# Splitting the 576-column float32 products as 512 + 64 instead of 288 + 288

## The chip, the core and the metric

The kernel runs on one core of one Trainium2 chip. The time is the device time of one execution in microseconds (us), as the median of three runs. The core has a matmul engine (TensorE, PE in the profile; its weight loads are listed as PEld), VectorE (DVE), ScalarE (ACT), GpSimd (POOL) and a queue for transfers (SyncE, SP). Matmul results land in PSUM, a buffer of 4096 float32 columns on 128 partitions here, which the kernel treats as eight banks of 512 columns. One matmul instruction fills at most 512 columns, all in one bank.

## The reference, cut to what matters

One inference step of two layers on two batches of tokens: a prompt of 512 tokens and 8 decode sequences of 8 tokens. Layer 0 mixes tokens with an RWKV-7 recurrence, layer 1 with a Conformer convolution; after each comes a gated ConvFFN. All is float32.

```python
def _trunk(x, ...):                        # run on the prompt, then on the decode tokens
    for i in range(DEPTH):
        h = _rmsnorm(x, norm_gain[i, 0])
        if i % 2 == 0:
            m = rwkv7_time_mix(h, ...)     # h @ wr, wk, wv; small low-rank products; scan; @ wo
        else:
            m = conformer_conv(h, ...)     # h @ w_in (1024 -> 2048), GLU, width-31 conv, LN, @ w_out
        x = x + _rmsnorm(m, norm_gain[i, 1])
        h = _rmsnorm(x, norm_gain[i, 2])
        f = conv_ffn(h, ...)               # (silu(g) * u) @ w_out, width-3 conv on h @ w_in
        x = x + _rmsnorm(f, norm_gain[i, 3])

def _rmsnorm(x, g):
    return x * rsqrt(mean(x * x, axis=-1) + 1e-6) * g
```

The model width is 1024.

## The kernel before

Prompt and decode tokens are worked on together: T = 512 + 64 = 576 columns, features on the partitions, so an activation is KT = 8 blocks of 128 features x 576 tokens. SEQ is 512, HALF is T // 2 = 288.

A "tile" of the program is one result in PSUM with a number t. `tset(t)` gives it one of four sets of two banks (1024 columns), so tile t may start once tile t - 4 was read out. TensorE counts finished tiles in the semaphore `tile_full`, the engine that reads a tile out counts in `tile_read`; ScalarE reads most tiles, VectorE those of the stage `pz` and of the FFNs.

Since 576 columns do not fit in one bank, `product` (L452 to L465) writes each term of a product as two matmuls with the same stationary operand: columns 0 to 287 into the first bank of the set, columns 288 to 575 into the second, each at the start of its bank. Below, such two matmuls are called a pair. Each float32 matmul stands in the trace as two records, each with a weight load of its own, so a pair is four records; the FFN matmuls (`parts`, L709 to L719), whose operands were split by hand into rounded float32 parts, are one record each.

The readers know of the two halves: `halves(t)` is the access pattern of 2 x 288 columns, and `two(ap)` cuts the destination in SBUF in the same manner. `bank2(t, n)` reads n columns in a row.

`product` serves, in this order: the norm sums (`norm_sums`, for the norms n0 to n7 except n2 and n6: a product with a constant matrix over 8 blocks, fed by squares that ScalarE writes into two buffers of `tmp`), the low-rank products `lo1` and `lo2`, the 1024 x 1024 products `k`, `r`, `v`, small head sums (`kks`, `pv`, `pb`, with 16 stationary columns), `kk`, the stages `pc` and `pz` after the scan, `wo`, and in layer 1 `glu` (16 tiles of 8 pairs), the LayerNorm sums `ln`, and `co`. The norm before each FFN (`n2`, `n6`) has pairs of its own at L743 to L745, one ahead of each 18 FFN matmuls. The scan between `v` and `pc` (L543 and L569 to L571) has matmuls of 128, 64 or 512 columns.

Two of the eight blocks of the width-31 convolution run on TensorE as 51 matmul pairs with diagonal matrices (L788 and L789), 512 and 64 columns wide into one set; ScalarE reads those two tiles with `bank2(t, T)`, 576 columns in a row (L1118). Five blocks and the rest of a sixth run on VectorE (L1606), one on GpSimd.

The order of work on each engine is written out by hand. Nothing is scheduled.

Of the kernel before, what the change touches and what calls it, by code (L numbers as in the profile page):

```python
# [2 lines left out]

# [4 lines left out]
ALU = mybir.AluOpType  # L8
ACT = mybir.ActivationFunctionType
# [3 lines left out]
P = 128  # L13
# [154 lines left out]
def build(nc, a, out):  # L168
    with ExitStack() as ctx:
# [106 lines left out]
        def tset(t):  # L276
            return (t % 4) * 1024

        def bank2(t, n, m=P):
            return ps[0:m, tset(t):tset(t) + n]  # L280

        def halves(t, m=P):
            return ps[0:m, tset(t):tset(t) + 1024].rearrange("p (z n) -> p z n", z=2)[:, :, 0:HALF]

        def two(ap):
            return ap.rearrange("p (z n) -> p z n", z=2)


        @block.sync
# [157 lines left out]
        def _(pe):  # L447
# [5 lines left out]
            def product(t, terms, m=P, mark=None):  # L453

                begin(t)
                for i, (lhs, rhs, pre) in enumerate(terms):
                    for w, v in pre:
                        pe.wait_ge(w, v)
                    st, sp = i == 0, i == len(terms) - 1
                    for z in range(2):  # L460
                        o = tset(t) + 512 * z
                        ins = pe.matmul(ps[0:m, o:o + HALF], lhs, rhs[:, HALF * z:HALF * z + HALF], start=st, stop=sp)  # L462
                    if mark is not None and not sp:
                        ins.then_inc(mark, 1)
                ins.then_inc(sm["tile_full"], 1)  # L465
# [265 lines left out]
            def ffn(l):  # L731
                w = FF[l]
                t0 = TB[f"f{l}"]

                name = ("n2", "n6")[l]
                s, n0 = tset(TB[name]), KT * norm_i[0]
                norm_i[0] += 1
                begin(t0 + LOOK - 1)
                pe.wait_ge(w["w_lo"], LOOK)
                for kt in range(KT):  # L740
                    pe.wait_ge(sm["sq_ready"], n0 + kt + 1)
                    for z in range(2):
# [77 lines left out]
        def _(act):  # L820
# [4 lines left out]
            def freed(ins):  # L825
                ins.then_inc(sm["tile_read"], 1)
# [11 lines left out]
            def norm(name, src, pre, eps=0, first=0, split=None):  # L838
# [12 lines left out]
                t = TB[name] + first  # L851
                tables(ACT.Sqrt)
                take(t)
                freed(f(two(tmp[:, 2, :]), halves(t), ACT.Sqrt, bias=con[:, C_EPS + eps:C_EPS + eps + 1]))  # L854
                norm_i[0] += 1

            def state_cols(name):
# [22 lines left out]
            t = TB["lo1"]  # L880
            take(t)

            freed(f(two(hwa[:, 0, :]), halves(t, m=LW), ACT.Tanh))
            take(t + 1)
            freed(f(two(hwa[:, 1, :]), halves(t + 1, m=LA), ACT.Copy))
            take(t + 2)
            freed(f(two(hg[:, 0, :]), halves(t + 2), ACT.Sigmoid))
            take(t + 3)
            freed(f(two(hg[0:LG - P, 1, :]), halves(t + 3, m=LG - P), ACT.Sigmoid))
            for n in range(KT):  # L890
                for q, (dst, b) in enumerate(((sg, "rwkv_w0"), (ag, "rwkv_a0"))):
                    t = TB["lo2"] + 2 * n + q
                    take(t)
                    freed(f(two(dst[:, n, :]), halves(t), ACT.Sigmoid, bias=pcol(b, n)))
# [13 lines left out]

            for n in range(KT):
                take(TB["r"] + n)  # L910
                freed(f(two(rb[:, n, :]), halves(TB["r"] + n), ACT.Copy))
                if n:
                    decays(n - 1)
            def blocks(dst, src, k, tok):
# [5 lines left out]
            for n in range(KT):  # L920
# [11 lines left out]
                        blocks(Af, kkb, k, tok)  # L932
                if n == 3:
                    take(TB["kks"])
                    freed(f(two(kn), halves(TB["kks"], m=NH), ACT.Sqrt))
                if n == 5:
                    for k in range(KT):
                        take(TB["kk"] + k)
                        if k + 2 == KT:
                            act.wait_ge(sm["prep_done"], KT)  # L940
                        freed(f(two(rinv[k]), halves(TB["kk"] + k), ACT.Copy))
                take(VTILES[n])
                freed(f(two(vb[:, n, :]), halves(VTILES[n]), ACT.Copy))
                if n == 0:
                    decays(KT - 1)

# [77 lines left out]
            for kt in range(KT):  # L1024
                t = TB["pc"] + kt
                take(t)
                f(two(yg[:, kt, :]), halves(t), ACT.Copy)
                freed(f(two(sqh[:, kt, :]), halves(t), ACT.Square))
            take(TB["pv"])
            freed(f(two(hsum[0]), halves(TB["pv"], m=NH), ACT.Sqrt, scale=1.0 / HS, bias=con[0:NH, C_EPS + 2:C_EPS + 3]))  # L1030
            take(TB["pb"])
            freed(f(two(hsum[1]), halves(TB["pb"], m=NH), ACT.Copy))

            def outputs(name):
                for n in range(KT):
                    take(TB[name] + n)
                    freed(f(two(mb[:, n, :]), halves(TB[name] + n), ACT.Copy))

            def w_hi(l, at, i=None):

# [64 lines left out]
            for n in range(KT):  # L1105
# [4 lines left out]
                if n >= 1:  # L1110
                    act.wait_ge(sm["glu_ready"], n)
                take(ta)
                freed(f(two(gsig[:, 1, :]), halves(ta), ACT.Identity, bias=pcol("conv_b_in", n)))
                take(tb)
                freed(f(two(gsig[:, 0, :]), halves(tb), ACT.Sigmoid, bias=pcol("conv_b_in", KT + n)))
            for m, kt in enumerate(DW_PE):
                take(TB["dw"] + m)
                freed(f(cvo[:, kt, :], bank2(TB["dw"] + m, T), ACT.Identity, bias=pcol("conv_dw_b", kt)))  # L1118
# [7 lines left out]
            freed(f(two(tmp[:, 3, :]), halves(TB["ln"]), ACT.Copy))  # L1126
            norm("ln", cvo, (sm["ln_v"], 0), eps=1, first=1)
            tables(ACT.Silu)
            for kt in range(KT):
# [1 line left out]
                f(cvo[:, kt, :], cvo[:, kt, :], ACT.Silu, scale=pcol("conv_ln_w", kt), bias=pcol("conv_ln_b", kt)).then_inc(sm["z_ready"], 1)  # L1131
            for n in range(KT):
                take(TB["co"] + n)
                freed(f(two(mb[:, n, :]), halves(TB["co"] + n), ACT.Identity, bias=pcol("conv_b_out", n)))
            norm("n5", mb, (sm["tile_read"], TB["co"]))
            ffn_first(1)
            state_cols("fst1")
# [13 lines left out]
        def _(dve):  # L1151
# [313 lines left out]
            for kt in range(KT):  # L1465
                t = TB["pz"] + 3 * kt
                g, b = tmp[:, 2 * (kt % 2), :], tmp[:, 2 * (kt % 2) + 1, :]
                if kt >= 2:
                    dve.wait_ge(sm["z_ready"], kt - 1)
                dve.wait_ge(sm["tile_full"], t + 1)  # L1470
                v.tensor_copy(two(g), halves(t)).then_inc(sm["tile_read"], 1)
                dve.wait_ge(sm["tile_full"], t + 2)
                v.tensor_tensor(two(b), two(vb[:, kt, :]), halves(t + 1), ALU.mult).then_inc(sm["tile_read"], 1)
                dve.wait_ge(sm["tile_full"], t + 3)
                v.scalar_tensor_tensor(two(yg[:, kt, :]), two(yg[:, kt, :]), pcol("rwkv_lnx_w", kt), halves(t + 2), ALU.mult, ALU.mult)\
# [260 lines left out]
```

## Time and profile before

| | |
|---|---|
| median of three runs | 2364.05 us (2363.53 to 2365.84) |
| profiled execution | 2365.84 us, span 2363.9 us |
| mean granted TensorE clock | 0.938 of full speed |
| PE busy | 2109.4 us, 89%, 12995 matmul records |
| DVE busy | 1330.1 us, 56% |
| ACT busy | 563.5 us, 24% |
| POOL busy | 515.6 us, 22% |
| chain that ended last, by engine | PE 61%, DVE 22%, issue 12%, ACT 3% |

The span is the time from the first to the last instruction; the profiled execution took 1.9 us more than its span. The chain that ended last goes back from the last instruction, at each step to what released it, and shows which work set the end. The ends of matmul records are modelled and records overlap, so a matmul's price is read from the distance between starts, or from the number of records in a stretch, and not from its duration.

### The profile page before, as it was taken

The page shows a single profiled execution, that of the slowest core. Times are in us where ns is not written, and L with a number is a line of the kernel's source. Part 1 is how long each engine was busy: PE and PEld are TensorE (multiplying, and loading weights), DVE is VectorE, ACT ScalarE, POOL GpSimd, SP SyncE. Part 2 cuts the span into 40 slices and gives each one's busy share as a digit, 9 for nine tenths or more (in the row PEclk, how much of TensorE's full clock was granted, in tenths as well). Part 3 has the DMA queues.
Part 4 walks back from the last instruction along what each step waited for, and adds up shares of the span by engine and source line. Part 5 has one row for each costly group of instructions (what it writes and reads, how often), then busy time and mean ns, then how long its engine had stood idle before and what let it go on. Part 6 is the DMA issues. An engine that isn't in the chain of part 4 may idle for free.

```text
span 2363.9 us, 33008 instructions
## 1 busy us (share of the span) xinstructions
PE 2109.4 (89%) x12995; PEld 1847.7 (78%) x12995; DVE 1330.1 (56%) x2206; ACT 563.5 (24%) x903; POOL 515.6 (22%) x496
## 2 busy tenths in 40 slices
PE   5999999999997699799899998799769797999985
PEld 3777689999996356589899898577447697998985
DVE  5237355656656842278358274589960785383563
ACT  2213232322222020233122121311021332122222
POOL 0000000000000000124444443079200244344440
PEclk8999899999999877999899999899879899999998
DMA  4022000000000030212322221221021122222221
GB/s 130 27 63 72 19 10 1 10 1 10 1 10 1 0 87 27 59 37 71 89 72 79 82 69 48 75 64 34 0 64 45 45 71 83 79 75 85 72 63 47
DMA packets 228490, 116.90 MB, mean 49 GB/s; under 512 B 26065, under 2 KB 226217, under 8 KB 228233
## 3 DMA queue, kind: packets, MB, share of 16 engines
q1 hardware_dynamic: 228377, 115.31, 17.2%
q8 instruction: 81, 1.33, 0.2%
q14 instruction: 32, 0.26, 0.0%
HBM read 109.33 MB, written 6.67 MB: 49 GB/s over the span
## 4 chain that ended last, share of the span: by engine, by line
PE 61%; DVE 22%; issue 12%; ACT 3%; DVEq 1%; DMA 1%; POOL 0%; ACTq 0%; SPq 0%; POOLq 0%
PE ps L462 25%; PE ps L717 20%; PE ps L543 15%; DVE arena L1606 6%; DVE arena L1523 2%; DVE arena L1519 1%; DVE arena L1528 1%; DVE arena L1502 1%; DVE arena L1356 1%; ACT hidsplit L1074 1%; DVE tmp L1410 1%; DVE tmp L1166 1%; DVE arena L1503 1%; DVE tmp L1427 1%; DVE arena L1522 1%
## 5 line engine op out<-in xcount | busy, mean ns | idle before, releaser
L1644 POOL TENSOR_TENSOR wsplit<-arena,wsplit 128x1024 fp32r<-128x1024 f32 x136 | 325.1, 2391 | 1403.5 <-ACT wsplit L1044 1403.5
L717 PE MATMUL ps<-hsplit,wsplit 128*128 128x288 f32 x4224 | 579.2, 299 | 20.5 <-POOL wsplit L1644 18.8
L717 PEld LDWEIGHTS ps<-hsplit,wsplit 128*128 128x128 f32 x4224 | 572.0, 191 | 26.3 <-POOL wsplit L1644 21.2
L462 PE MATMUL ps<-arena 128*128 128x288 f32 (+4 forms) x2048 | 523.8, 420 | 18.3 <-ACT arena L1131 6.5
L462 PEld LDWEIGHTS ps<-arena 128*128 128x128 f32 (+4 forms) x2048 | 396.0, 194 | 145.0 <-issue 25.9
L543 PE MATMUL ps<-arena 128*128 128x128 f32 (+2 forms) x2992 | 392.2, 285 | 48.4 <-DVE arena L1356 14.5
L543 PEld LDWEIGHTS ps<-arena 128*128 128x128 f32 x2992 | 359.9, 194 | 77.3 <-DVE arena L1356 19.3
L717 PE MATMUL ps<-hidsplit,wsplit 128*128 128x288 f32 x2112 | 297.6, 305 | 48.5 <-DVE hidsplit L1532 48.5
L717 PEld LDWEIGHTS ps<-hidsplit,wsplit 128*128 128x128 f32 x2112 | 295.6, 197 | 49.9 <-DVE hidsplit L1532 49.9
L1044 ACT ACTIVATE wsplit<-arena 128x1024 fp32r<-128x1024 f32 x136 | 138.9, 1051 | 224.8 <-PE ps L717 214.0
L1606 DVE SCALAR_TENSOR_TENSOR arena<-arena,par 128x512 f32<-128x512 f32 x322 | 174.7, 622 | 0.1
L1522 DVE SCALAR_TENSOR_TENSOR arena<-arena,par 128x512 f32<-128x512 f32 x176 | 140.1, 796 | 26.2 <-DVE arena L1519 6.7
L1166 DVE RECIPROCAL tmp<-tmp 128x576 f32<-128x576 f32 x9 | 33.8, 3753 | 211.3 <-ACT tmp L854 211.3
L1518 DVE TENSOR_SCALAR arena<-arena,par 128x512 f32<-128x512 f32 x88 | 139.8, 1589 | 18.5 <-DVE arena L1504 18.5
L917 ACT ACTIVATE arena<-arena 64x256 f32<-64x256 f32 x148 | 61.2, 414 | 214.4 <-PE ps L543 212.1
L1542 DVE TENSOR_TENSOR arena<-arena,ps 128x576 f32<-128x576 f32 x32 | 24.1, 754 | 149.8 <-PE ps L717 149.8
L1074 ACT ACTIVATE hidsplit<-arena 128x576 f32 x44 | 30.2, 686 | 255.4 <-DVE arena L1528 255.4
L543 PE MATMUL ps<-tmp,arena 128*128 128x128 f32 (+2 forms) x432 | 86.5, 313 | 0.7 <-ACT arena L973 0.7
L1675 POOL COPY arena<-arena 128x16 f32 x80 | 38.8, 486 | 200.6 <-DVE arena L1523 200.6
L1228 DVE SCALAR_TENSOR_TENSOR arena<-arena,par 128x576 f32<-128x576 f32 x48 | 35.4, 814 | 83.4 <-PE ps L462 83.4
L462 PE MATMUL ps<-tmp,con 128*128 128x288 f32 x224 | 62.3, 437 | 16.5 <-ACT tmp L846 16.5
L1358 DVE TENSOR_TENSOR arena<-arena,ps 128x512 f32<-128x512 f32 x84 | 57.6, 687 | 28.9 <-PE ps L543 26.4
(191 smaller groups left out, 1847.4 us busy)
## 6 DMA issues: line engine op xcount, KB each, us to landing
arena<-ffn_w_in SPq DMA_DIRECT2D x88, 512.0 KB, 3.9
arena<-ffn_w_out SPq DMA_DIRECT2D x32, 512.0 KB, 4.1
arena<-conv_w_in SPq DMA_DIRECT2D x16, 512.0 KB, 4.0
arena<-ffn_w_out SPq DMA_DIRECT2D x16, 384.0 KB, 3.3
arena<-rwkv_wk SPq DMA_DIRECT2D x8, 512.0 KB, 5.7
arena<-rwkv_wr SPq DMA_DIRECT2D x8, 512.0 KB, 4.0
arena<-rwkv_wv SPq DMA_DIRECT2D x8, 512.0 KB, 4.1
arena<-rwkv_wo SPq DMA_DIRECT2D x8, 512.0 KB, 5.0
```

What stands on the lines that cost most here:

```text
L462: ins = pe.matmul(ps[0:m, o:o + HALF], lhs, rhs[:, HALF * z:HALF * z + HALF], start=st, stop=sp)
L543: return pe.matmul(o, lhs, rhs, start=start, stop=stop)
L717: ins = pe.matmul(ps[:, s + 512 * z:s + 512 * z + HALF], lhs(u, i), rhs[:, v, i, HALF * z:HALF * z + HALF], start=i == 0 and n == 0, stop= ...
L917: ins = f(dst[e:e + 64, k, e:e + 64], src[e:e + 64, k, tok], ACT.Copy)
L1044: f(wsplit[:, at % 4, 0], ring[:, at % 2], ACT.Copy).then_inc(FF[l]["w_hi"], 1)
L1074: f(hidsplit[:, 0, bass.ds(i * 2 + q, 1), :], cv[:, 2 * q:2 * q + 1, :], ACT.Copy).then_inc(w["hid_hi"], 1)
L1166: seq(v.reciprocal(tmp[:, 2, :], tmp[:, 2, :]))
L1358: fin(g, v.tensor_tensor(TT[:, k, :], TT[:, k, :], bk(g, 3, 4, P), ALU.add))
L1518: v.tensor_scalar(cv[:, j, 0:SEQ], rp[:, 0:SEQ], tap(0), bias, ALU.mult, ALU.add).then_inc(chain, 1)
L1522: v.scalar_tensor_tensor(cv[:, j, 0:SEQ], rp[:, n:n + SEQ], tap(n), cv[:, j, 0:SEQ], ALU.mult, ALU.add).then_inc(chain, 1)
L1606: ins = v.scalar_tensor_tensor(dst, src, w, dst, ALU.mult, ALU.add)
L1644: p.tensor_tensor(wsplit[:, at % 4, 1], ring[:, at % 2], wsplit[:, at % 4, 0].bitcast(F32), ALU.subtract)\
```

## The change

Every pair of `product` and of the FFN norms is cut at column 512: a matmul of 512 columns fills the first bank, one of 64 columns starts the second. A tile then lies in 576 columns in a row, and all readers of these tiles take `bank2(t)` in place of `halves(t)`; `halves` and `two` are gone. The FFN matmuls (`parts`) and their readers keep 288 + 288. The number of instructions is the same on every engine. (After 17 blank lines at the head of the file and what the edit takes away, the lines of the changed kernel have other numbers.)

```diff
-        def bank2(t, n, m=P):
+        def bank2(t, n=T, m=P):
             return ps[0:m, tset(t):tset(t) + n]
-
-        def halves(t, m=P):
-            return ps[0:m, tset(t):tset(t) + 1024].rearrange("p (z n) -> p z n", z=2)[:, :, 0:HALF]
-
-        def two(ap):
-            return ap.rearrange("p (z n) -> p z n", z=2)
...
                     st, sp = i == 0, i == len(terms) - 1
-                    for z in range(2):
-                        o = tset(t) + 512 * z
-                        ins = pe.matmul(ps[0:m, o:o + HALF], lhs, rhs[:, HALF * z:HALF * z + HALF], start=st, stop=sp)
+                    pe.matmul(ps[0:m, tset(t):tset(t) + SEQ], lhs, rhs[:, 0:SEQ], start=st, stop=sp)
+                    ins = pe.matmul(ps[0:m, tset(t) + SEQ:tset(t) + T], lhs, rhs[:, SEQ:T], start=st, stop=sp)
...
-                    for z in range(2):
-                        ins = pe.matmul(ps[:, s + 512 * z:s + 512 * z + HALF], con[:, C_MEAN:C_MEAN + P],
-                                        tmp[:, kt % 2, HALF * z:HALF * z + HALF], start=kt == 0, stop=kt == KT - 1)
+                    pe.matmul(ps[:, s:s + SEQ], con[:, C_MEAN:C_MEAN + P], tmp[:, kt % 2, 0:SEQ], start=kt == 0, stop=kt == KT - 1)
+                    ins = pe.matmul(ps[:, s + SEQ:s + T], con[:, C_MEAN:C_MEAN + P], tmp[:, kt % 2, SEQ:T], start=kt == 0, stop=kt == KT - 1)
...
-                freed(f(two(kb[:, n, :]), halves(TB["k"] + n), ACT.Copy))
+                freed(f(kb[:, n, :], bank2(TB["k"] + n), ACT.Copy))
...
-                v.tensor_copy(two(g), halves(t)).then_inc(sm["tile_read"], 1)
+                v.tensor_copy(g, bank2(t)).then_inc(sm["tile_read"], 1)
```

All the other readers (some twenty lines) change as the last two do.

TensorE's row at the first norm, before. `tmp` holds the squares, `con` the constant matrix; the two rows after it are transposes of parameters:

```order
L473 MATMUL ps<-con,arena 128x128 x32
L473 MATMUL ps<-con,arena 128x64 x8
L462 MATMUL ps<-tmp,con 128x288 x16
L473 MATMUL ps<-con,arena 128x128 x6
L473 MATMUL ps<-con,arena 128x112
```

The end of the same stretch in the changed kernel (L471 and L472 are the two matmuls of `product` there, L483 the transposes):

```order
L472 MATMUL ps<-tmp,con 128x64
L471 MATMUL ps<-tmp,con 128x512
L472 MATMUL ps<-tmp,con 128x64
L471 MATMUL ps<-tmp,con 128x512
L472 MATMUL ps<-tmp,con 128x64
L483 MATMUL ps<-con,arena 128x128 x6
L483 MATMUL ps<-con,arena 128x112
```

The sixteen matmuls of 288 columns are now eight of 512 and eight of 64 in turn; nothing moved past anything else.

TensorE at the norm ahead of an FFN, before (L743 is the norm's pair, L717 the FFN's matmuls of three tiles):

```order
L743 MATMUL ps<-tmp,con 128x288 x2
L717 MATMUL ps<-hsplit,wsplit 128x288 x18
L743 MATMUL ps<-tmp,con 128x288 x2
L717 MATMUL ps<-hsplit,wsplit 128x288 x18
L743 MATMUL ps<-tmp,con 128x288 x2
```

and in the changed kernel:

```order
L752 MATMUL ps<-tmp,con 128x512
L753 MATMUL ps<-tmp,con 128x64
L727 MATMUL ps<-hsplit,wsplit 128x288 x18
L752 MATMUL ps<-tmp,con 128x512
L753 MATMUL ps<-tmp,con 128x64
```

The FFN's own matmuls keep their 288 columns and their place.

## Rows read from the trace of the kernel before

**Rows 1.** The page: the chain that ended last, by line.

```profile
PE ps L462 25%; PE ps L717 20%; PE ps L543 15%; DVE arena L1606 6%; DVE arena L1523 2%; DVE arena L1519 1%; DVE arena L1528 1%; DVE arena L1502 1%; DVE arena L1356 1%; ACT hidsplit L1074 1%; DVE tmp L1410 1%; DVE tmp L1166 1%; DVE arena L1503 1%; DVE tmp L1427 1%; DVE arena L1522 1%
```

**Rows 2.** The chain in order of time: start us, length us, what.

```profile
41.18 258.93 PE ps L462 x1024
...
831.96 148.23 PE ps L462 x480
...
981.58 8.40 PE ps L462 x32
...
1482.98 6.33 PE ps L462 x24
...
1490.09 1.28 ACT L835
...
1515.26 64.88 PE ps L462 x256
...
1758.29 64.54 PE ps L462 x256
```

**Rows 3.** Timeline of DVE in `glu`: start, length, instruction, [idle before <-releaser].

```profile
1580.93 0.79 DVE L1561 TENSOR_TENSOR arena<-arena 128x512 f32<-128x512 f32 x1 [7.42 <-ACT arena L1115]
```

**Rows 4.** Whole span, L462, then L743: stretch, length, PE busy (records), clock, DMA.

```profile
0.00:2364.00 2364.00, 671.48 (x2528) 0.94 0.17 49
...
0.00:2364.00 2364.00, 20.36 (x64) 0.94 0.17 49
```

**Rows 5.** Weight loads of L462 by form: stationary rows*columns, records | busy, mean ns.

```profile
L462 PEld LDWEIGHTS ps<-arena 128*128 128x128 f32 x1824 | 351.0, 193 | 113.6 <-issue 15.4 <-ACT arena L894 0.4
...
L462 PEld LDWEIGHTS ps<-arena 128*64 128x64 f32 x64 | 9.6, 152 | 14.4 <-issue 8.6 <-DVE arena L1228 0.2
...
L462 PEld LDWEIGHTS ps<-arena,con 128*16 128x16 f32 x96 | 9.1, 97 | 14.2 <-issue 0.4 <-ACT arena L1028 0.4
...
L462 PEld LDWEIGHTS ps<-arena 128*32 128x32 f32 x32 | 3.4, 110 | 4.4 <-issue 0.4
```

**Rows 6.** Stretches of L462: length, PE busy (records), granted clock, DMA.

```profile
60.00:160.00 100.00, 100.00 (x412) 1.00 0.15 43
265.00:277.00 12.00, 12.00 (x26) 0.50 0.00 1
862.00:919.00 57.00, 57.00 (x112) 0.50 0.00 0
1496.00:1503.00 7.00, 3.88 (x8) 0.54 0.00 0
...
1756.00:1762.00 6.00, 3.71 (x8) 0.50 0.00 0
```

**Rows 7.** Timeline of PE, convolution on TensorE: first pairs and the last.

```profile
1644.15 1.07 PE L788 MATMUL ps<-arena 128*128 128x512 f32 x2
1645.06 0.33 PE L789 MATMUL ps<-arena 128*128 128x64 f32 x2
...
1696.08 1.07 PE L788 MATMUL ps<-arena 128*128 128x512 f32 x2
```

**Rows 8.** Timeline of PE in the scan and behind it.

```profile
396.27 0.39 PE L543 MATMUL ps<-tmp,arena 128*128 128x64 f32 x2
396.50 1.06 PE L543 MATMUL ps<-arena 128*128 128x128 f32 x8
...
789.40 0.63 PE L543 MATMUL ps<-con,arena 128*128 128x64 f32 x2
789.82 3.70 PE L543 MATMUL ps<-tmp,arena 128*128 128x512 f32 x4
793.34 0.57 PE L543 MATMUL ps<-arena 128*128 128x64 f32 x4
```

**Rows 9.** ScalarE's reads of 576 PSUM columns: in a row (L1118), in halves (L1134).

```profile
L1134 ACT ACTIVATE arena<-ps,par 128x576 f32<-128x576 f32 x8 | 5.9, 741 | 54.2 <-PE ps L462 54.2
...
L1118 ACT ACTIVATE arena<-ps,par 128x576 f32<-128x576 f32 x2 | 1.5, 740 | 41.2 <-PE ps L789 41.2
```

More of the change, by code:

```diff
@@ L853, in norm @@
                 take(t)
-                freed(f(two(tmp[:, 2, :]), halves(t), ACT.Sqrt, bias=con[:, C_EPS + eps:C_EPS + eps + 1]))
+                freed(f(tmp[:, 2, :], bank2(t), ACT.Sqrt, bias=con[:, C_EPS + eps:C_EPS + eps + 1]))
                 norm_i[0] += 1
@@ L881, in _ @@
             take(t)
-            freed(f(two(hwa[:, 0, :]), halves(t, m=LW), ACT.Tanh))
+            freed(f(hwa[:, 0, :], bank2(t, m=LW), ACT.Tanh))
             take(t + 1)
-            freed(f(two(hwa[:, 1, :]), halves(t + 1, m=LA), ACT.Copy))
+            freed(f(hwa[:, 1, :], bank2(t + 1, m=LA), ACT.Copy))
             take(t + 2)
-            freed(f(two(hg[:, 0, :]), halves(t + 2), ACT.Sigmoid))
+            freed(f(hg[:, 0, :], bank2(t + 2), ACT.Sigmoid))
             take(t + 3)
-            freed(f(two(hg[0:LG - P, 1, :]), halves(t + 3, m=LG - P), ACT.Sigmoid))
+            freed(f(hg[0:LG - P, 1, :], bank2(t + 3, m=LG - P), ACT.Sigmoid))
             for n in range(KT):
@@ L893, in _ @@
                     take(t)
-                    freed(f(two(dst[:, n, :]), halves(t), ACT.Sigmoid, bias=pcol(b, n)))
+                    freed(f(dst[:, n, :], bank2(t), ACT.Sigmoid, bias=pcol(b, n)))
             for n in range(KT):
                 take(TB["k"] + n)
-                freed(f(two(kb[:, n, :]), halves(TB["k"] + n), ACT.Copy))
+                freed(f(kb[:, n, :], bank2(TB["k"] + n), ACT.Copy))
             def decays(kt):
@@ L910, in _ @@
                 take(TB["r"] + n)
-                freed(f(two(rb[:, n, :]), halves(TB["r"] + n), ACT.Copy))
+                freed(f(rb[:, n, :], bank2(TB["r"] + n), ACT.Copy))
                 if n:
@@ L934, in _ @@
                     take(TB["kks"])
-                    freed(f(two(kn), halves(TB["kks"], m=NH), ACT.Sqrt))
+                    freed(f(kn, bank2(TB["kks"], m=NH), ACT.Sqrt))
                 if n == 5:
@@ L940, in _ @@
                             act.wait_ge(sm["prep_done"], KT)
-                        freed(f(two(rinv[k]), halves(TB["kk"] + k), ACT.Copy))
+                        freed(f(rinv[k], bank2(TB["kk"] + k), ACT.Copy))
                 take(VTILES[n])
-                freed(f(two(vb[:, n, :]), halves(VTILES[n]), ACT.Copy))
+                freed(f(vb[:, n, :], bank2(VTILES[n]), ACT.Copy))
                 if n == 0:
@@ L1026, in _ @@
                 take(t)
-                f(two(yg[:, kt, :]), halves(t), ACT.Copy)
-                freed(f(two(sqh[:, kt, :]), halves(t), ACT.Square))
+                f(yg[:, kt, :], bank2(t), ACT.Copy)
+                freed(f(sqh[:, kt, :], bank2(t), ACT.Square))
             take(TB["pv"])
-            freed(f(two(hsum[0]), halves(TB["pv"], m=NH), ACT.Sqrt, scale=1.0 / HS, bias=con[0:NH, C_EPS + 2:C_EPS + 3]))
+            freed(f(hsum[0], bank2(TB["pv"], m=NH), ACT.Sqrt, scale=1.0 / HS, bias=con[0:NH, C_EPS + 2:C_EPS + 3]))
             take(TB["pb"])
-            freed(f(two(hsum[1]), halves(TB["pb"], m=NH), ACT.Copy))
+            freed(f(hsum[1], bank2(TB["pb"], m=NH), ACT.Copy))
             def outputs(name):
@@ L1036, in outputs @@
                     take(TB[name] + n)
-                    freed(f(two(mb[:, n, :]), halves(TB[name] + n), ACT.Copy))
+                    freed(f(mb[:, n, :], bank2(TB[name] + n), ACT.Copy))
             def w_hi(l, at, i=None):
@@ L1112, in _ @@
                 take(ta)
-                freed(f(two(gsig[:, 1, :]), halves(ta), ACT.Identity, bias=pcol("conv_b_in", n)))
+                freed(f(gsig[:, 1, :], bank2(ta), ACT.Identity, bias=pcol("conv_b_in", n)))
                 take(tb)
-                freed(f(two(gsig[:, 0, :]), halves(tb), ACT.Sigmoid, bias=pcol("conv_b_in", KT + n)))
+                freed(f(gsig[:, 0, :], bank2(tb), ACT.Sigmoid, bias=pcol("conv_b_in", KT + n)))
             for m, kt in enumerate(DW_PE):
                 take(TB["dw"] + m)
-                freed(f(cvo[:, kt, :], bank2(TB["dw"] + m, T), ACT.Identity, bias=pcol("conv_dw_b", kt)))
+                freed(f(cvo[:, kt, :], bank2(TB["dw"] + m), ACT.Identity, bias=pcol("conv_dw_b", kt)))
             take(TB["go"])
@@ L1125, in _ @@
             take(TB["ln"])
-            freed(f(two(tmp[:, 3, :]), halves(TB["ln"]), ACT.Copy))
+            freed(f(tmp[:, 3, :], bank2(TB["ln"]), ACT.Copy))
             norm("ln", cvo, (sm["ln_v"], 0), eps=1, first=1)
@@ L1133, in _ @@
                 take(TB["co"] + n)
-                freed(f(two(mb[:, n, :]), halves(TB["co"] + n), ACT.Identity, bias=pcol("conv_b_out", n)))
+                freed(f(mb[:, n, :], bank2(TB["co"] + n), ACT.Identity, bias=pcol("conv_b_out", n)))
             norm("n5", mb, (sm["tile_read"], TB["co"]))
@@ L1470, in _ @@
                 dve.wait_ge(sm["tile_full"], t + 1)
-                v.tensor_copy(two(g), halves(t)).then_inc(sm["tile_read"], 1)
+                v.tensor_copy(g, bank2(t)).then_inc(sm["tile_read"], 1)
                 dve.wait_ge(sm["tile_full"], t + 2)
-                v.tensor_tensor(two(b), two(vb[:, kt, :]), halves(t + 1), ALU.mult).then_inc(sm["tile_read"], 1)
+                v.tensor_tensor(b, vb[:, kt, :], bank2(t + 1), ALU.mult).then_inc(sm["tile_read"], 1)
                 dve.wait_ge(sm["tile_full"], t + 3)
-                v.scalar_tensor_tensor(two(yg[:, kt, :]), two(yg[:, kt, :]), pcol("rwkv_lnx_w", kt), halves(t + 2), ALU.mult, ALU.mult)\
+                v.scalar_tensor_tensor(yg[:, kt, :], yg[:, kt, :], pcol("rwkv_lnx_w", kt), bank2(t + 2), ALU.mult, ALU.mult)\
                     .then_inc(sm["tile_read"], 1)
```

## The prediction, made before the changed kernel was run

> **What bounds the kernel now.** I read the chain that ended last first. By line it is led by L462, the matmuls of `product`, with 25%; the FFN's matmuls (L717) and the scan's (L543) follow and are not touched [rows 1]. In order of time [rows 2] the chain then shows where L462 sits in it as an unbroken run, with TensorE waiting for nobody: 1024 records from 41 us (`lo1` to the end of `v`), 480 records from 832 us (`pc` to the end of `wo`), 256 records at 1515 us (the first half of `glu`) and 256 at 1758 us (`co`). The second half of `glu` is not in the chain: VectorE waits 7.42 us for its fourth block at 1580.93 and from there its convolution sets the pace until 1735 us [rows 3]. So a pair that gets dearer lengthens the program directly in four long stages, and in the norms.
>
> How many pairs there are: L462 has 2528 records, L743 has 64 [rows 4]; at four records a pair that is 632 and 16 pairs, 648 in all.
>
> **What the change does to a pair.** It leaves the 576 columns, the number of instructions and the number of weight loads as they are. What changes is how weight loads lie beside matmuls: each record has its own load, and it is hidden as long as the record before it streams longer than the load takes.
>
> Before: at full clock 412 records of 288 columns start in 100 us [rows 6], that is 0.2427 us each and 0.971 us a pair.
>
> After: the trace of before holds the same shape already. The convolution on TensorE runs pairs of 512 + 64 columns with 128 stationary columns, at full clock (two 512-column records go by in 0.91 us there, 0.455 each, against 3.52 us for four, 0.88 each, at half clock [rows 7, 8]). From the third pair at 1644.15 to the 51st at 1696.08 there are 48 steps in 51.93 us: 1.082 us a pair [rows 7]. So a pair costs 0.111 us more.
>
> Where it comes from: two records of 64 columns in the scan take 0.23 us from start to start of what follows, 0.115 each, and eight of 128 columns follow them at much the same distance [rows 8]. Half the columns cost the same time, so it is the weight load that is seen there, not the stream. The load of the same kind also stands in the rows as a fixed amount by stationary columns: mean 193 ns at 128 columns, 152 at 64, 110 at 32, 97 at 16 [rows 5]. A 64-column stream at full clock would be about 288/64 times shorter than 0.243, some 0.054 us; the two short records of a pair thus add twice 0.057, which is the 0.11 found above by another way.
>
> The Trainium skill (TensorE: Matmul & The Clock Gate, section "Back-to-back issue gap") gives the distance of isolated matmuls by moving columns alone, N/2.4 plus 2.5 ns. By that rule 64 and 512 columns add up to what 288 and 288 do, and the change would cost nothing. The trace does not agree: 1.082 against 0.971 us [rows 6, 7]. The Trainium skill (the same title, section "LDWEIGHTS (loading the stationary operand)") prices a load by its stationary columns, 107 ns for 128, and that speaks against the change; the 0.115 us of the 64-column records agrees [rows 8].
>
> Three kinds of pairs need a look of their own.
>
> - Thin stationary operands. 64, 96 and 32 records have 64, 16 and 32 stationary columns [rows 5], 48 pairs (`lo1` and the head sums). Their loads are shorter by 41 to 96 ns, so the 64-column stream hides most or all of them. I take nothing; the bounds are 0 and the full 0.111, that is 0 to 5.3 us. Nothing in the rows lets them gain: the columns are the same.
> - Half clock. In several stretches the granted clock is 0.50, TensorE's lower level of 1.2 GHz, behind stretches with waits, or with few active rows as in `kk` and `pz`. There 288-column records come every 57/112 = 0.51 us [rows 6]. At that level two records of 64 columns take 0.42 us (0.21 each) and four of 512 take 3.52 (0.88 each) [rows 8]. A pair would go from 4 x 0.51 = 2.04 to 2 x 0.88 + 2 x 0.21 = 2.18 us, 0.14 more; by doubling the full-clock amount it is 0.22 more. I take 0.21, so 0.10 above the warm price. The records at half clock are 26 + 112, and 8, 10, 5, 8 and 8 in five shorter stretches, of which the first and the last stand in [rows 6]: 177, or 44 pairs; with some of L743's, 48. That is 48 x 0.10 = 4.8 us more, with bounds of 1.4 and 5.3.
> - Norms. In n0, n3, n5, n7 and the LayerNorm the chain leaves TensorE after 24 records and goes through ScalarE's table load of 1.28 us, with the last square before it and the first root behind it [rows 2]. The last two pairs of such a norm lie beside that: at 0.971 us each they end 0.1 to 0.2 us ahead of ScalarE (1482.98 + 6.33 + two pairs is 1491.25; the table is loaded at 1490.09 + 1.28 = 1491.37, and a one-column activation stands between it and the root), and two pairs grow by 0.22. So only 6 of their 8 pairs count. In n1 (from 981.58) all 32 records are on the chain [rows 2]; I count n4, which starts at half clock, in the same way.
>
> **The sum.** Pairs on the path with a full load: first stage 256 less 24 thin in `lo1` and 8 in `kks`, 224; `pc` to `wo` 120 less 16 thin, 104; `glu` 64; `co` 64; n0, n3, n5, n7 and the LayerNorm 6 each and two of the LayerNorm's mean, 32; n1 and n4 8 each, 16; n2 and n6 16, since there the norm's pairs and the FFN's matmuls alternate on a busy TensorE. Together 520. At 0.111 us: 57.7 us. With 4.8 for the half clock: 62.5 us.
>
> The readers: ScalarE reads 576 columns of PSUM in 740 ns in a row and in 741 ns in halves [rows 9], with the same kind of bias. So `bank2` in place of `halves` brings nothing, and most of these reads lie beside the next tile's matmuls. For VectorE's three reads in `pz` no row shows the form in a row; TensorE is the bound there, so a few ns either way are hidden. A tile's last record is now short, so its result comes some 0.1 us sooner after its start, once per stage end; I leave it out (under 2 us in all).
>
> The second half of `glu` (64 pairs, 7.1 us more) is covered by VectorE's convolution, behind which TensorE waits again before the last LayerNorm pairs. If that cover were gone it would cost those 7.1 us.
>
> The sum is made against the profiled execution of 2365.84 us, 1.9 over its span of 2363.9 us, which gives 2428.3. That execution was 1.8 us over the median of 2364.05; against the median it is 2426.5.
>
> **The rivals.**
>
> - The short record costs only its stream, its weight load being hidden further ahead or shared. Then a pair costs what it did, and the time is 2364 us give or take 3: not slower. (The rule of the Trainium skill on isolated matmuls, named above, would have it so.) For it speaks only that two 512-column records would hide more than one load; against it the 1.082 us of 48 pairs of the very same shape [rows 7], where the long record could have hidden as much. The point from which it decides: a distance between pairs under 0.98 us. Chance 4%. A gain of over 5 us would need the pair under 0.963 us, for which I see nothing: 1%.
> - Other engines hide the slower products. It needs TensorE to wait on other work in the four stages; the chain shows 2016 records there in unbroken runs [rows 2]. Were the first stage alone covered, the sum would be 62.5 less 25.6 (224 x 0.111 and its half-clock pairs), 2401 us. Chance 3%.
> - The clock falls more. With 0.111 of 1.082 us the array is idle for a tenth of each pair, and in `kk` and `pz`, where few rows are active, the clock is on the edge. If about 6 us of `pz` and 4 us of `kk` that now run at full clock fall to 1.2 GHz, some ten pairs cost 1.1 us more each, 11 us: 2438. If a whole 64-pair product ran at half clock it would be 70 us more, 2497. Against it: the pairs at 1645 us ran without a loss of pace for 50 us [rows 7]. Chance 10% for the first, 2% for the second.
>
> **How the numbers follow.** The forecast has 80%: 2426.5 us. Its own range: the thin pairs 0 to +5.3, half clock -3.4 to +0.5, the ends of tiles -2, the norms' cover +1.1, some 10% of the price per pair, since the convolution's pairs have a wait each and a moving operand in pieces of 8 (+-5.8). Added as they are likely to fall together, 2416 to 2435. To leave out no more than 2 in 10 I take in the first case of the clock: 2415 to 2440. What a measurement can tell from no change is about 0.2%, 4.7 us. Faster by more than that has 1%, within it 4%, slower 95%.
>
> **What would show it.** In the profile after, the gemm stages hold about 370 records in 100 us at full clock (4 per 1.082 us) instead of 412; the run from `lo1` to `v` takes about 285 us instead of 258.9 and `co` about 72 instead of 64.5; the weight loads ahead of the 64-column records stand with idle before them; ScalarE's reads of 576 columns stay at 650 to 741 ns; VectorE's wait for the fourth `glu` block grows by about 7 us and no other stage changes. The prediction is wrong if the pair's distance is not near 1.08 us, or if the mean granted clock falls by more than 0.01.

## The result

The changed kernel takes 2418.97 us (median of four runs, 2417.84 to 2420.63), the kernel before 2364.95 us in the four runs beside it: 54.0 us more, a ratio of 1.0235 (95% interval 1.0224 to 1.0248). The forecast was 2426.5 us, 62.5 more. So the direction and the mechanism came out, and the size was 8 us too large against these four runs. The record holds 19 more executions of the changed kernel: 17 have a median of 2421.5 us (2416.95 to 2425.29; the chip is not noted), and two, of 3070 and 4074 us, fell in a slow state and are left out. With the 2362.5 to 2364.7 us of the kernel before in the runs of the experiments, the 17 give 57 to 59 us more, so the excess of the forecast is known as 4 to 8 us. Where it lies is worked out below, as far as the traces allow.

The page of the changed kernel, its chain by line. L471 and L472 are the 512- and 64-column matmuls of `product`, L727 the FFN's matmuls, L553 the scan's:

```profile
PE 62%; DVE 21%; issue 12%; ACT 3%; DVEq 1%; DMA 1%; POOL 0%; ACTq 0%; SPq 0%; POOLq 0%
PE ps L471 23%; PE ps L727 19%; PE ps L553 14%; DVE arena L1615 6%; PE ps L472 4%; DVE arena L1532 1%; DVE arena L1528 1%; DVE arena L1537 1%; DVE arena L1511 1%; DVE arena L1365 1%; ACT hidsplit L1083 1%; DVE tmp L1419 1%; DVE tmp L1175 1%; DVE arena L1512 1%; DVE tmp L1436 1%
```

Against [rows 1] L462's 25% of 2363.9 us has become 27% of 2418.1 us in two lines, some 591 and 653 us (the shares are whole per cent); no other line's share has grown.

Two stretches of the changed kernel (length, PE busy and records, granted clock, DMA), one at full and one at half clock, to be read beside [rows 6]:

```profile
60.00:160.00 100.00, 100.00 (x373) 1.00 0.12 37
...
888.00:945.00 57.00, 57.00 (x105) 0.50 0.00 0
```

373 records in 100 us where there were 412: 1.07 us a pair with the thin pairs of `lo1` in the stretch. The timeline of TensorE in the `k` product gives the pair alone (start, length, instruction):

```profile
100.37 1.08 PE L471 MATMUL ps<-arena 128*128 128x512 f32 x2
101.28 0.33 PE L472 MATMUL ps<-arena 128*128 128x64 f32 x2
101.45 0.65 PE L471 MATMUL ps<-arena 128*128 128x512 f32 x1
```

From 100.37 to 101.45 it is 1.08 us, as the convolution's pairs had shown [rows 7]. And the weight loads, grouped by line in the page of the changed kernel:

```profile
L472 PEld LDWEIGHTS ps<-arena 128*128 128x128 f32 (+4 forms) x1024 | 198.0, 193 | 261.4 <-issue 261.4
...
L471 PEld LDWEIGHTS ps<-arena 128*128 128x128 f32 (+4 forms) x1024 | 158.3, 195 | 19.3 <-issue 18.7
```

A load is as long as before, 193 to 195 ns. The page puts 261.4 us of idle time before L472's loads (before the change it had 145.0 before all of L462's): the load's path now stands still while the 512-column matmuls stream. Behind the long records the loads then crowd (start, length, instruction):

```profile
111.02 0.19 PEld L472 LDWEIGHTS ps<-arena 128*128 128x128 f32 x1 [0.24 <-issue]
111.13 0.30 PEld L471 LDWEIGHTS ps<-arena 128*128 128x128 f32 x2
```

Three loads start 0.11 us apart here (two of 0.19 us end after 0.30 us). The mean granted clock is 0.938 in both profiled executions; the slower pairs did not push the clock down.

How far each stage starts later than before, counted from the first matmul of each trace:

| at the start of | later by, us | the stage before it added |
|---|---|---|
| `lo1` | 0.2 | n0 and the work before it 0.2 (0.7) |
| end of `v` | 24.4 | products 24.2 (expected 25.6) |
| `pc` | 25.9 | scan 1.5 (0) |
| n1 (end of `wo` 39.9) | 39.7 | 14.0 (14.3) |
| n3 | 40.0 | n1, n2 and the first FFN 0.2 (2.0) |
| `glu` | 40.5 | n3 and n4 0.5 (1.8) |
| ninth `glu` tile | 47.2 | 6.7 (7.4) |
| last LayerNorm-mean pairs | 45.3 | convolution -1.9 (0) |
| `co` | 46.6 | LayerNorm 1.3 (1.2) |
| n5 | 53.7 | 7.1 (7.3) |
| n7 | 54.1 | n5, n6 and the second FFN 0.4 (1.8) |
| end of n7 | 54.5 | 0.4 (0.7) |

The four long products (first three, `wo`, `glu`, `co`) are 1.4 + 0.3 + 0.7 + 0.2 us under their forecast. By this table what is missing is mostly in the norms and FFNs (1.7 in place of 7.0) and in the convolution, and the scan has 1.5 too much.

The table compares one trace with one trace, and a stage that no edit touched differs between traces by as much as these differences. `lo1` to the end of `v`, start to start, takes 258.6 to 259.3 us in the traces of e1, e5, e7, e8, e9 and e10 (the experiments below, all with 288 + 288 there) and 261.2 in the kernel before; with 512 + 64 it takes 285.2, 285.2 and 285.0 (changed kernel, e4, e11). Against the other traces this stage grew by 26 us, a little over the forecast. `pc` to `wo` takes 146.3 to 151.3 us in traces of the same pairs, the scan 528.2 to 530.6, n1 to n3 499.8 to 501.4. Only what repeats is firm: the price of a pair, and the convolution's 1.9 us (155.8 to 156.0 us from the ninth `glu` tile to the last LayerNorm-mean pairs in the traces of before, e1, e2, e5, e7, e8 and e9; 153.7 to 153.9 in the changed kernel, e4 and e6).

### The profile page after: what moved, and what is told of

Its sections match the earlier page's. It is cut to its first block, busy times and chain, and to the rows that moved or that the text cites. A ratio compares the mean times of both kernels' runs of the same rounds, so it can differ in the third digit from the quotient of the medians.

```text
span 2418.1 us, 33008 instructions
## 1 busy us (share of the span) xinstructions
PE 2176.1 (90%) x12995; PEld 1753.6 (73%) x12995; DVE 1328.9 (55%) x2206; ACT 564.9 (23%) x903; POOL 512.5 (21%) x496
## 4 chain that ended last, share of the span: by engine, by line
PE 62%; DVE 21%; issue 12%; ACT 3%; DVEq 1%; DMA 1%; POOL 0%; ACTq 0%; SPq 0%; POOLq 0%
PE ps L471 23%; PE ps L727 19%; PE ps L553 14%; DVE arena L1615 6%; PE ps L472 4%; DVE arena L1532 1%; DVE arena L1528 1%; DVE arena L1537 1%; DVE arena L1511 1%; DVE arena L1365 1%; ACT hidsplit L1083 1%; DVE tmp L1419 1%; DVE tmp L1175 1%; DVE arena L1512 1%; DVE tmp L1436 1%
## 5 line engine op out<-in xcount | busy, mean ns | idle before, releaser
L727 PE MATMUL ps<-hsplit,wsplit 128*128 128x288 f32 x4224 | 575.9, 298 | 21.3 <-POOL wsplit L1653 19.8
L471 PE MATMUL ps<-arena 128*128 128x512 f32 (+4 forms) x1024 | 572.1, 642 | 18.2 <-ACT arena L1140 6.4
L727 PEld LDWEIGHTS ps<-hsplit,wsplit 128*128 128x128 f32 x4224 | 569.4, 190 | 24.3 <-POOL wsplit L1653 22.4
L553 PE MATMUL ps<-arena 128*128 128x128 f32 (+2 forms) x2992 | 392.8, 285 | 46.7 <-DVE arena L1365 14.9
L553 PEld LDWEIGHTS ps<-arena 128*128 128x128 f32 x2992 | 359.3, 194 | 76.9 <-DVE arena L1365 19.9
L472 PEld LDWEIGHTS ps<-arena 128*128 128x128 f32 (+4 forms) x1024 | 198.0, 193 | 261.4 <-issue 261.4
L727 PE MATMUL ps<-hidsplit,wsplit 128*128 128x288 f32 x2112 | 296.0, 304 | 48.9 <-DVE hidsplit L1541 48.9
L727 PEld LDWEIGHTS ps<-hidsplit,wsplit 128*128 128x128 f32 x2112 | 294.0, 196 | 50.3 <-DVE hidsplit L1541 50.3
L471 PEld LDWEIGHTS ps<-arena 128*128 128x128 f32 (+4 forms) x1024 | 158.3, 195 | 19.3 <-issue 18.7
L472 PE MATMUL ps<-arena 128*128 128x64 f32 (+4 forms) x1024 | 172.3, 251 | 0.0
L553 PE MATMUL ps<-tmp,arena 128*128 128x128 f32 (+2 forms) x432 | 86.6, 314 | 0.4 <-ACT arena L982 0.4
```

What stands on the lines that cost most here:

```text
L471: pe.matmul(ps[0:m, tset(t):tset(t) + SEQ], lhs, rhs[:, 0:SEQ], start=st, stop=sp)
L472: ins = pe.matmul(ps[0:m, tset(t) + SEQ:tset(t) + T], lhs, rhs[:, SEQ:T], start=st, stop=sp)
L553: return pe.matmul(o, lhs, rhs, start=start, stop=stop)
L727: ins = pe.matmul(ps[:, s + 512 * z:s + 512 * z + HALF], lhs(u, i), rhs[:, v, i, HALF * z:HALF * z + HALF], start=i == 0 and n == 0, stop= ...
```

## The experiments

Twelve more kernels were run. Ratios are against the kernel before, run beside them on the same chip (2362.5 to 2364.7 us).

### e1: only the readers

```diff
-                        ins = pe.matmul(ps[0:m, o:o + HALF], lhs, rhs[:, HALF * z:HALF * z + HALF], ...)
+                    c = cut(t); b = tset(t) + SEQ          # cut(t) is 288 here, 512 for the two conv tiles
+                    pe.matmul(ps[0:m, b - c:b], lhs, rhs[:, 0:c], ...)
+                    ins = pe.matmul(ps[0:m, b:b + T - c], lhs, rhs[:, c:T], ...)
...
-            return ps[0:m, tset(t):tset(t) + n]
+            o = tset(t) + (SEQ - cut(t) if n == T else 0)
+            return ps[0:m, o:o + n]
```

> The pairs are cut at 288 + 288 again, but laid so that the 576 columns lie in a row (column 224 of the set to column 799), and every reader takes them in a row as in the changed kernel. Theory A (the whole cost is the weight load that a short record cannot hide): as the kernel before, 2365 us, within 3. Rival B (part of the cost lies with the readers, or with a tile in a row across two banks): between 2370 and 2419.

Measured: 2363.05 us, ratio 0.9999 (0.9990 to 1.0009). The readers and the place of a tile across two banks have no measurable part in the 54 us. Rival B falls.

### e2 and e3: other cuts

The same kernel with `cut(t)` 448 and 480.

> Same, cut at 448 + 128. Theory A: a record of 128 columns streams about 0.109 us, a load takes 0.112, so a pair costs 0.974 to 0.978 us instead of 0.971 and the program 2365 + 2 = 2367 us. Rival C (an uneven cut costs in itself, whatever the length of the short record): most of the 54 us stays, over 2400. Rival B adds what e1 shows.

> Same, cut at 480 + 96. Theory A: a 96-column record streams 0.0825 us and is held to 0.112 by the load, twice a pair: 0.059 us more a pair, a little over half of the 0.111 of the changed kernel; 2365 + 28 = 2393 us (2389 to 2397). Rival D (a fixed price for any record shorter than the 128 stationary columns): 2419 as with 64. Rival C: about 2419 too.

Measured: 448 + 128 takes 2365.14 us, 1.0005 (0.9995 to 1.0015); 480 + 96 takes 2391.51 us, 1.0118 (1.0101 to 1.0136), 28.8 us more. The same 100 us of `lo1` and `k`, in e2:

```profile
60.00:160.00 100.00, 100.00 (x409) 1.00 0.14 43
```

and in e3:

```profile
60.00:160.00 100.00, 100.00 (x391) 1.00 0.14 40
```

With the 412 of before and 373 after, the number of records falls as the short record gets shorter than 128 columns, and hardly before. That is Theory A's line: a load of some 0.112 us less the stream of the short record (0.109 us for 128 columns, 0.0825 for 96, 0.054 for 64). An uneven cut in itself costs nothing (rival C falls), and 96 columns cost half of what 64 do (rival D falls).

### e6: the same moving columns, half the stationary ones

```diff
-                        terms.append((ring[:, w % RING, kt, :], src[:, kt, :], p))
+                        terms.append((ring[:, w % RING, kt, 0:P // 2 if name in ("k", "r") else P], src[:, kt, :], p))
...
-                    product(WTILE[w], terms)
+                    product(WTILE[w], terms, m=P // 2 if name in ("k", "r") else P)
```

> The changed kernel with half of the stationary columns left out of the products k and r (64 in place of 128, so output rows 64 to 127 are not computed); moving columns, instructions and waits are the same. Theory A (the short record waits for a weight load whose length goes by the stationary columns): 128 pairs fall from 1.082 to 0.976 us, 13.6 us less than the changed kernel: ratio to before 1.0177 in place of 1.0235. Rival D (a record of 64 moving columns has a fixed price): no difference, 1.0235.

Measured: 2408.22 us, ratio 1.0183 (1.0170 to 1.0196). In the stretch that now holds only `k` and `r`:

```profile
100.00:200.00 100.00, 100.00 (x412) 1.00 0.23 69
```

In the same stretch the kernel before has 414 records and the changed kernel 372:

```profile
100.00:200.00 100.00, 100.00 (x414) 1.00 0.23 69
...
100.00:200.00 100.00, 100.00 (x372) 1.00 0.21 63
```

So 512 + 64 columns go at nearly the pace of before. The loads of e6, to be read beside those of the changed kernel above, start 0.06 us apart behind a long record in place of 0.11:

```profile
151.15 0.14 PEld L472 LDWEIGHTS ps<-arena 128*64 128x64 f32 x1 [0.29 <-issue]
151.21 0.20 PEld L471 LDWEIGHTS ps<-arena 128*64 128x64 f32 x2
```

Fewer stationary columns shorten the load and also halve the PSUM rows that are written; the starts of the loads tell the two apart, for it is the loads that crowd. So it is the weight load that the short record's pair waits for, and the distance of loads goes by the stationary columns. With e2 and e3 this settles the cause.

### e4: the cover of the late glu tiles

`cut(t)` is 288 for the last eight `glu` tiles and 512 for all others.

> The changed kernel, with the last eight of the sixteen glu tiles (64 pairs) cut at 288 + 288 again. If VectorE's convolution covers them, as the prediction has it: 2419 us as the changed kernel, within 1.5, though TensorE has 7.1 us less to do. Rival (they are on the path): 2412.

Measured: 2419.69 us, 1.0238 (1.0224 to 1.0253), as the changed kernel (1.0235). On the path the 7.1 us would have made it 1.0205. TensorE's two waits for VectorE behind the `glu` tiles, in e4

```profile
1759.95 1.53 PE L489 MATMUL ps<-con,arena 128*120 128x128 f32 x6 [15.71 <-DVE arena L1591]
...
1780.55 2.08 PE L477 MATMUL ps<-arena,con 128*128 128x512 f32 x2 [11.00 <-DVE arena L1623]
```

and in the changed kernel:

```profile
1760.44 1.53 PE L483 MATMUL ps<-con,arena 128*120 128x128 f32 x6 [8.77 <-DVE arena L1583]
...
1781.04 2.08 PE L471 MATMUL ps<-arena,con 128*128 128x512 f32 x2 [11.13 <-DVE arena L1615]
```

The 7 us that the late tiles gain only lengthen the first wait (15.71 for 8.77 us). So 64 of the 648 pairs were free, as the prediction had it.

### e5: only the norms

`cut(t)` is 512 for the norm and LayerNorm tiles (and the convolution's two), 288 for all others.

> Only the norms (80 of the 648 pairs, with the LayerNorm's two products) are cut at 512 + 64; all other pairs are 288 + 288 laid in a row. By the prediction's price of 0.111 us for each of the 64 pairs it counted on the path: 7.7 us with the half clock, 2371 us over a kernel before of 2363. Theory N (a norm's pairs already ran at 1.03 us before, since every first record waits for its square and its weight load is seen then; only 0.05 us is added, 0.11 in n2 and n6): 3.5 to 4.5 us, about 2367.

Measured: 2367.97 us, ratio 1.0026 (1.0015 to 1.0037), that is 3.5 to 8.7 us: the time does not tell the two apart. The trace does, as far as the pair goes. Norm n1 in e5:

```profile
978.54 1.10 PE L477 MATMUL ps<-tmp,con 128*128 128x512 f32 x2 [1.40 <-ACT tmp L863]
979.47 0.33 PE L478 MATMUL ps<-tmp,con 128*128 128x64 f32 x2
979.64 1.08 PE L477 MATMUL ps<-tmp,con 128*128 128x512 f32 x2
980.55 0.33 PE L478 MATMUL ps<-tmp,con 128*128 128x64 f32 x2
980.72 1.08 PE L477 MATMUL ps<-tmp,con 128*128 128x512 f32 x2
```

1.10 and 1.08 us a pair. Before, the 32 records of n1 lay in 8.40 us [rows 2]; less the tail of the last (0.41, its modelled length, for 0.24), that is 1.03 us a pair, not 0.971. Some of these pairs wait for their square, so that their load starts late already: in n1 of the kernel before, the third pair's load starts at 983.61 us, behind the square that ends at 983.56. So the change adds 0.05 us to such a pair and not 0.111; from the first record to what follows, n1, n3 and n5 each grow from 8.23 to 8.67 us.

### e7, e8 and e9: the FFN's matmuls

The FFN's tiles laid in a row, and cut at 288 (e7), 512 (e8) and 352 (e9); VectorE reads a tile's prompt part with one instruction.

```diff
-                    for z in range(2):
-                        ins = pe.matmul(ps[:, s + 512 * z:s + 512 * z + HALF], lhs(u, i), rhs[:, v, i, HALF * z:HALF * z + HALF],
+                    for o, e in ((0, FCUT), (FCUT, T)):
+                        ins = pe.matmul(ps[:, s + SEQ - FCUT + o:s + SEQ - FCUT + e], lhs(u, i), rhs[:, v, i, o:e],
...
-                                v.tensor_tensor(raw[:, j, 2:2 + HALF], ps[:, s:s + HALF], tmp[:, 2, 0:HALF], ALU.mult)
-                                v.tensor_tensor(raw[:, j, 2 + HALF:2 + SEQ], ps[:, s + 512:s + 512 + SEQ - HALF], tmp[:, 2, HALF:SEQ], ALU.mult)
+                                v.tensor_tensor(raw[:, j, 2:2 + SEQ], ps[:, s:s + SEQ], tmp[:, 2, 0:SEQ], ALU.mult)
```

> All product pairs 288 + 288 in a row as in e1, and the FFN tiles too are laid in a row at 288 + 288, so VectorE reads the prompt's 512 columns of a tile with one instruction in place of two (452 and 382 ns, starting 0.37 and 0.30 us apart, against some 0.74). 88 tiles: at most 6 us less, if VectorE set the pace throughout; nothing, if TensorE does. I expect 0 to 3 us less than before, since TensorE was busy all the time in most of the FFN's loop.

> As e7, but the FFN's rounded matmuls (6336 records, one per matmul) are cut at 512 + 64, the other pairs stay at 288 + 288. Theory A carried over: a 64-column record streams 0.027 us there and must wait for a load that the trace does not show alone; the last 64-column record before an FFN load takes 0.084 in the changed kernel. With 0.056 to 0.084 for the short record and 0.216 for the long one a pair costs 0.272 to 0.300 in place of 0.262, times 3168: 32 to 120 us more. Rival E (rounded operands load fast enough): 2363, or less, as a 512-column record wastes less per column.

> As e7 (all in a row, product pairs 288 + 288), with the FFN's pairs cut at 352 + 224. From e8 (0.313 + 0.030 us a pair for 512 + 64): Theory L, a rounded weight load takes about 0.130 us, so a record of 288 columns (0.1225 us of stream) is already held by its load at 0.131, and any shorter record is too: 0.149 + 0.131 = 0.280 us a pair in place of 0.262; 3168 pairs at the 70% that reached the time in e8 (180 of 257 us): 40 us more, about 2403 over 2363. Rival F (0.131 is the stream plus 9 ns for each record, and only very short records wait): 0.155 + 0.104 = 0.259, no change, 2363.

Measured: e7 2363.65 us, ratio 0.9999 (0.9990 to 1.0008): no gain, TensorE sets the pace. e8 2542.58 us, 1.0759 (1.0745 to 1.0773), 180 us more. e9 2371.09 us, 1.0040 (1.0026 to 1.0054), 8 us more. The same 40 us of the FFN in e7, in e8 and in e9:

```profile
1160.00:1200.00 40.00, 40.00 (x303) 1.00 0.28 80
```

```profile
1160.00:1200.00 40.00, 40.00 (x236) 1.00 0.23 66
```

```profile
1160.00:1200.00 40.00, 40.00 (x297) 1.00 0.27 79
```

That is 0.264, 0.339 and 0.269 us a pair. My range of 32 to 120 us for e8 was too low, since I took the short record's price from a place where an FFN load follows it. Theory L (a rounded load takes 0.130 us and holds the 288-column record already) gave 0.280 for e9 and falls; rival F gave 0.259 and a flat time, and falls too. The price found for the float32 products comes near both: in e8's trace the closest loads of the FFN start 0.107 us apart, and with a short stream of 0.027 or 0.093 us one exposure per pair adds 0.080 and 0.014 us, where the rows have 0.075 and 0.005. It is a fit to two points, not a test. Why only 8 of the 16 us that e9's pairs add up to (3168 times 0.005) reached the time is open.

### e10 and e11: without GpSimd's convolution

All but one tap of the block that GpSimd computes is left out, from the kernel before (e10) and from the changed one (e11).

> The kernel before, with all but one tap of GpSimd's convolution block left out, so GpSimd does nothing beside VectorE's convolution. For comparison with e11. From the first pair of the ninth glu tile to the last LayerNorm-mean pairs the kernel before takes 155.8 us and the changed kernel 153.9. If VectorE's short operations are slowed by GpSimd working at the same time (mean 491 ns, median 281 before), the stretch gets several us shorter here.

> The changed kernel with the same left out. If the 1.9 us given back in that stretch come from GpSimd getting further on while VectorE waits longer for glu, they vanish: the stretch is as long as in e10, within 0.3 us. If they come from something else (TensorE's pace, the readers), e11 is again 1.9 us shorter than e10.

Measured, one execution each: 2336.96 and 2402.86 us. The stretch from the ninth `glu` tile to the last LayerNorm-mean pairs was 155.8 us before and 153.9 after the change; it is 125.0 in e10 and 132.1 in e11. So the first expectation held (the stretch is 31 us shorter without GpSimd), and of the second neither half did: e11 is longer than e10, by 7.1 us. VectorE's 64-column operations of the convolution, in the kernel before, in e10 and in the changed kernel (count | busy us, mean ns):

```profile
L1606 DVE SCALAR_TENSOR_TENSOR arena<-arena,par 128x64 f32<-128x64 f32 x161 | 79.9, 496 | 0.0
```

```profile
L1606 DVE SCALAR_TENSOR_TENSOR arena<-arena,par 128x64 f32<-128x64 f32 x161 | 45.0, 279 | 0.0
```

```profile
L1615 DVE SCALAR_TENSOR_TENSOR arena<-arena,par 128x64 f32<-128x64 f32 x161 | 77.2, 480 | 0.0
```

Beside GpSimd an operation of 64 columns takes 496 ns in the mean, alone 279: 35 us in all. The 512-column ones hardly differ (748 and 744 ns). The Trainium skill (SBUF — State Buffer, section "SBUF: two separate sides") says that a VectorE operation with two inputs in SBUF and a GpSimd operation that reads SBUF lock each other out for a whole instruction. The rows agree as far as they go: these operations read two inputs in SBUF, and in the kernel before they reach 1.4 us, in e10 0.7 us at most. Freed of it VectorE keeps up with TensorE and waits for each `glu` block. Its waits for the fifth block, in e10 and in e11:

```profile
1593.50 0.69 DVE L1561 TENSOR_TENSOR arena<-arena 128x512 f32<-128x512 f32 x1 [0.83 <-ACT arena L1115]
```

```profile
1645.45 0.69 DVE L1570 TENSOR_TENSOR arena<-arena 128x512 f32<-128x512 f32 x1 [2.62 <-ACT arena L1124]
```

Now all sixteen `glu` tiles are on the path, and the change costs 65.9 us (2402.86 less 2336.96, single executions) instead of 54; 9.0 of the 11.9 us more lie in this stretch. So the cover of the late pairs is VectorE slowed by GpSimd. That the 1.9 us given back in the changed kernel come from less overlap of the two (480 for 496 ns, 161 times, is 2.6 us; the longer 512-column operations take back some) is in keeping with the rows, but e11 could not show it, because it removed the cover as well. That e4 gives back the same (153.7 us), with its late `glu` tiles at 288 + 288, shows only that it does not hang on those tiles; the cause stays open.

### e12: a version that beats both

The kernel before, with GpSimd's block given to TensorE and 16 of TensorE's taps of block 5 to VectorE.

```diff
-DW_DVE, DW_POOL, DW_PE = (0, 2, 4, 6, 7), 1, (5, 3)
-DW_TAPS = {5: 20, 3: CW}
+DW_DVE, DW_PE = (0, 2, 4, 6, 7), (5, 1, 3)
+DW_TAPS = {5: 4, 1: CW, 3: CW}
```

> The kernel before (pairs 288 + 288), with GpSimd's convolution block moved: TensorE takes it whole (31 taps), and hands 16 of its 20 taps of block 5 to VectorE; GpSimd does nothing in this stage. From e10 (27 us less without GpSimd's block, VectorE's part over at 1702 us instead of 1735): VectorE has 16 more taps at 0.65 us, to 1712; TensorE has 66 taps at 1.08 us from 1642 us on, to 1713. So the stage ends about 21 us sooner and the program takes 2342 us (2338 to 2348), less than both kernels. If instead GpSimd's share was worth having, because VectorE is not slowed by it: 2363 or more.

Measured: 2356.14 us, ratio 0.9958 (0.9945 to 0.9972), 8.5 us less than before and under my 2338 to 2348 in gain. The stage itself ended as planned: VectorE's subtraction of the mean starts at 1723 us in place of 1740. Then the next thing is late:

```profile
1749.59 10.68 PE L462 MATMUL ps<-arena 128*128 128x288 f32 x36 [14.76 <-DMA arena<-conv_w_out]
```

TensorE waits 14.76 us for the weights of `co`, which the SP queue issues behind 72 small stores of the convolution's state. In the kernel before TensorE does not wait for this transfer. In e10 it already waited 13.4 us for it, so the 26 us of e10 are no full measure of GpSimd's block, and the estimate made from e10 overlooked that the stores follow TensorE's part of the convolution: they start at 1715.69 us in e12 and at 1695.94 in e10. Issuing the transfer ahead of the stores was not tried.

## Why the prediction was right, and where its sizes were off

- **What bounds the kernel.** Right for the four long products (52.0 us by the table) and for the late `glu` tiles (e4).
- **The price of a pair, 0.111 us, from the convolution's pairs.** Right: 1.08 us in the trace after; e3 and e6 show the weight load as its cause. The doubt about those pairs' own waits and pieces of 8 columns was not needed.
- **Thin pairs at nothing.** Right: the last 8 thin pairs of `lo1`, the 8 of `kks` and the 16 of `pv` and `pb` take the same time in both traces, within 0.01 us.
- **Half clock.** The sum took 0.21 us more for each pair. In `pz` half of the pairs do grow by that (from 890.51 to 892.64 is 2.13 us, before four records of 0.48), the others, which read `hg`, by 0.11; over the 26 pairs of this stretch the mean goes from 2.06 to 2.23 us, 0.16 more. So this term was some 0.05 us a pair too high, 2 us over its 48 pairs.
- **Norms: the step that failed.** The sum charged each of the 64 norm pairs that it counted 0.111 us and more, 7.7 us with the half clock. Before the change a norm's pair already took 1.03 us, as its first record waits for a square; n1's row in [rows 2] showed it, 8.40 us for 32 records, and was read for its count only. The change adds 0.05; for n0, n1, n3, n4, n5 and n7 that is 2.5 us in the two traces, where 4.6 were charged. In n2 and n6, where one pair stands among FFN matmuls, it adds 0.11, but the FFN behind took that up again: over the two FFNs the shift against the kernel before shrank by 0.9 us (end of n2 to n3) and by 0.55 us (end of n6 to n7). Why an FFN gives this back was not tested, and it is less than the 1.6 us by which n1 to n3 differs between traces of the same pairs.
- **The readers at nothing.** Right (e1). In the changed kernel ScalarE reads `co` in 741 ns, as in [rows 9].
- **The cover of the convolution.** Right in kind, but it was taken as fixed. VectorE's wait for the fourth `glu` block was to grow by about 7 us, with no other stage changed; it grew by 3.6, from 7.42 [rows 3] to 11.00 us:

```profile
1628.09 0.73 DVE L1570 TENSOR_TENSOR arena<-arena 128x512 f32<-128x512 f32 x1 [11.00 <-ACT arena L1124]
```

  and still the stretch behind it was 1.9 us shorter than before.
- **The rivals.** "The short record costs only its stream" and "other engines hide it" fell by the first comparison. "The clock falls more" did not happen: 0.938 in both. The rule of the Trainium skill on isolated matmuls (TensorE: Matmul & The Clock Gate, section "Back-to-back issue gap") would have left the time as it was; the measured 1.08 us decides against applying it where each matmul loads its weights, and agrees with what the same section says of such a stream, that load and matmul together set the spacing.

## What to carry to other kernels

Where every matmul brings its own weight load, the shortest matmul of a split sets the price: keep each one at least as long as the load. For the float32 products here that was 128 moving columns for 128 stationary ones: cut 576 as 288 + 288 or 448 + 128, not as 512 + 64. For the FFN's rounded matmuls, one record each, 224 columns already cost a little (e9); 288 + 288 is the cut there. A tile that lies in a row over two banks can be had with any cut, by ending the first piece at the bank's edge; here it was worth nothing. Before pricing a changed instruction, divide the row that will be replaced by its count in each place it occurs: the norms' pairs stood at 1.03 us and not at 0.97, and that was some 2 us of the excess. And before placing a few microseconds in stages, compare a stage that was not touched: here such stages differed by some 2 to 5 us from trace to trace.

## What the runs showed of the hardware

- At full clock the weight loads of `product` that follow a long record start 0.11 us apart with 128 stationary columns, whether the short record streams 96 or 64 columns (e3, changed kernel), and 0.06 us apart with 64 stationary columns, where the 64-column record is free again (e6).
- The FFN's rounded matmuls, one record each, lose too: a pair takes 0.264 us at 288 + 288, 0.269 at 352 + 224, 0.339 at 512 + 64 (e7 to e9). I had expected a smaller loss.
- VectorE's small two-input operations took 496 ns beside GpSimd and 279 ns alone, and one block of the convolution on GpSimd made the kernel 26 us slower than leaving that block out (e10, one execution). With the block on TensorE and 16 taps moved to VectorE the whole kernel is 8.5 us faster (e12).
